# A paged-attention block reads its compression input in contiguous runs and takes its page numbers from SBUF

**Trace summary.** How to read it: one execution, slowest core, us unless ns; L and a number is a source line. 1 busy time by engine, 2 the same in 40 slices (tenths; PEclk the granted TensorE clock), 3 DMA queues, 4 the chain that set the end, 5 groups by cost and what they waited for, 6 DMA issues and landing times. The chain is left out here.

```text
span 3268.9 us, 49787 instructions
## 1 busy us (share of the span) xinstructions
PE 2742.4 (84%) x18609; PEld 2328.9 (71%) x18609; DVE 1302.6 (40%) x2405; ACT 733.8 (22%) x1077; POOL 138.2 (4%) x308
## 2 busy tenths in 40 slices
PE   6999998899947886677898954888998899879787
PEld 3999998889935765577898953456555665557587
DVE  3336996445612333445234610123222321225644
ACT  2333333323402221122133310011111110112331
POOL 1000000000040000000000030000000000000000
PEclk7999999999968998789798985999998999886889
DMA  5566897537889996384387667355435544513272
GB/s 160 184 203 222 313 331 259 199 123 282 300 280 377 398 395 241 106 296 167 139 304 267 213 175 268 114 192 184 157 121 187 184 142 135 188 66 111 85 256 78
DMA packets 260298, 686.66 MB, mean 210 GB/s; under 512 B 31781, under 2 KB 83789, under 8 KB 256523
## 3 DMA queue, kind: packets, MB, share of 16 engines
q1 hardware_dynamic: 216428, 420.10, 37.8%
q0 software_dynamic: 17312, 229.03, 19.6%
q10 hardware_dynamic: 26400, 35.46, 2.9%
HBM read 631.32 MB, written 250.80 MB: 270 GB/s over the span
## 5 line engine op out<-in xcount | busy, mean ns | idle before, releaser
L392 DVE TENSOR_TENSOR w_lo<-w,w_hi 128x2048 fp32r<-128x2048 f32 x180 | 412.7, 2301 | 422.8 <-ACT w_hi L333 401.5
L304 PE MATMUL zb<-xh,w_hi 128*128 128x320 f32 x1664 | 494.5, 310 | 33.0 <-ACT w_hi L329 20.7
L333 ACT CAST w_hi<-w 128x2048 fp32r<-128x2048 f32 x176 | 335.5, 1908 | 728.2 <-PE zb L304 220.3
L304 PE MATMUL zb<-xT_lo,w_hi 128*128 128x320 f32 x1664 | 492.6, 310 | 0.0
L304 PEld LDWEIGHTS zb<-xh,w_hi 128*128 128x128 f32 x1664 | 315.4, 190 | 34.3 <-ACT w_hi L329 20.8
L304 PEld LDWEIGHTS zb<-xT_lo,w_hi 128*128 128x128 f32 x1664 | 313.9, 189 | 0.2
L310 PE MATMUL zb<-xh,w_lo 128*128 128x320 f32 x1664 | 265.3, 311 | 17.0 <-DVE w_lo L392 17.0
L310 PEld LDWEIGHTS zb<-xh,w_lo 128*128 128x128 f32 x1664 | 252.1, 190 | 18.0 <-DVE w_lo L392 18.0
L304 PE MATMUL zc<-xh,w_hi 128*128 128x320 f32 x704 | 211.0, 314 | 22.3 <-ACT w_hi L333 15.1
L1796 PE MATMUL hb<-xtc,cmp_w 128*128 128x254 f32 x512 | 221.3, 606 | 6.7 <-issue 3.3
L1796 PE MATMUL m<-xtc,cmp_w 128*128 128x254 f32 x512 | 220.6, 605 | 0.0
(11 more groups left out here) (351 smaller groups left out, 3825.5 us busy)
## 6 DMA issues: line engine op xcount, KB each, us to landing
out<-in_cache_a_kv POOLq DMA_DIRECT2D x32, 4080.0 KB, 17.2
w<-in_w_in_even SPq DMA_DIRECT2D x104, 1024.0 KB, 6.0
ka<-in_cache_a_kv SPq DMA_DIRECT2D x24, 2048.0 KB, 19.9
va<-in_cache_a_kv SPq DMA_DIRECT2D x24, 2048.0 KB, 19.5
w<-in_w_in_odd SPq DMA_DIRECT2D x44, 1024.0 KB, 6.2
raw<-in_cache_c_kv SPq DMA_DIRECT2D x128, 256.0 KB, 2.6
sel<-in_cache_c_kv SPq DMA_DIRECT2D x128, 256.0 KB, 2.6
out<-in_cache_a_kv POOLq DMA_DIRECT2D x8, 4032.0 KB, 15.3
```

Source lines behind the costliest of these rows:

```text
L304: ins = pe.matmul(self.banks[c][:, 0:T], self.hi[:, q % 2, j, c * P:(c + 1) * P], x[:, q * self.kq + j, :], start=(q == 0 and j == 0 and m ...
L333: act.copy(self.hi[:, q % 2, :, :], self.wt[:, q % 4, :, :]).then_inc(self.hi_ready, 1)
L392: dve.tensor_tensor(self.lo[:, q, :, :], self.wt[:, q, :, :], self.hi[:, q % 2, :, :], ALU.subtract).then_inc(self.lo_ready, 1)
```

**Starting point.**

| what | us |
|---|---|
| median of 3 runs (3275.68 to 3283.25) | 3275.92 |
| the profiled execution | 3270.58 |
| its span, first to last instruction | 3268.9 |
| TensorE matmul busy in it | 2742.4 (84%) |
| VectorE, ScalarE busy in it | 1302.6, 733.8 |

**Task.**

```python
def compress(x, pos, w1, b1, w2):                  # CMP_BLK = 32, CMP_STRIDE = 16
    b, l = x.shape[:2]
    n_ch = l // CMP_STRIDE
    ch = x[:, :n_ch * CMP_STRIDE].reshape(b, n_ch, CMP_STRIDE, C_KV_HEADS, HEAD_DIM)
    blocks = jnp.concatenate([ch[:, :-1], ch[:, 1:]], axis=2) + pos[None, None, :, None, :]
    h = jax.nn.silu(jnp.einsum('bnlgd,lde->bnge', blocks, w1) + b1)
    return jnp.einsum('bnge,ed->bngd', h, w2)

def paged_past(i):
    return cache_c_kv[i][page_table].reshape(db, past, 4, C_KV_HEADS, HEAD_DIM)
```

**Modification.** Two things change in `block_sample_c`. The tile `xt` is laid out anew, [channel, block of 4, row within a stride of 16, stride number] in place of [channel, block of 4, row]. The copy out of PSUM does the reordering: it reads the bank with a step of 16 elements and writes runs of 8. The matmul of row `l` then reads two contiguous runs of 127 elements. And the page table is loaded into SBUF once (tile `pt`, 128 numbers), at the head of SyncE's program; each `load(b)` reads its 16 numbers from there into 16 registers, and `raw` and `sel` both use them.

```diff
@@ -1508,10 +1508,11 @@
         k.compress = cmp = Compress(k)
+        pt = k.sb("pt", [1, NB * NPG], I32)
         raw = k.sb("raw", [P, NPG, 2 * CKV])
         sel = k.sb("sel", [P, NPG, 2 * CKV])
         win = k.sb("win", [P, WIN // P, 2 * CKV])
-        xt = k.sb("xtc", [P, 4, PAST])
+        xt = k.sb("xtc", [P, 4, CS, PAST // CS])
@@ -1565,6 +1566,7 @@
             def _(sp):
+                sp.dma_start(pt[:, :], k.page_table.rearrange("b n -> (b n)").unsqueeze(0)).then_inc(pt_in, 16)
                 cmp.sync(sp)
@@ -1573,15 +1575,19 @@
+                sp.wait_ge(pt_in, 16)
+
                 def load(b, first=False):
+                    _, numbers = nc.values_load_multi_w_load_instructions(
+                        pt[0:1, bass.ds(b * NPG, NPG)], engines=[mybir.EngineType.SP], min_val=0, max_val=k.cache_c_kv.shape[0] - 1)
+
                     def pages(dst, sems, lo, hi, frees, free_at):
                         for pg in range(NPG):
                             n = pg * NPIECE // NPG
                             if not first and pg % (NPG // NPIECE) == 0:
                                 sp.wait_ge(frees, free_at(n))
                                 settle(sp, k)
-                            page = sp.value_load(k.page_table[bass.ds(b, 1), pg:pg + 1], min_val=0, max_val=k.cache_c_kv.shape[0] - 1)
-                            sp.dma_start(dst[:, pg, :], k.cache_c_kv[bass.ds(page, 1)].rearrange("a t c g d -> (a t) (c g d)")[:, lo:hi]
+                            sp.dma_start(dst[:, pg, :], k.cache_c_kv[bass.ds(numbers[pg], 1)].rearrange("a t c g d -> (a t) (c g d)")[:, lo:hi]
                                          ).then_inc(sems[n], 16)
@@ -1660,7 +1666,8 @@
-                    copy(xt[:, :, q * P:(q + 1) * P], bank[:, :].rearrange("p (c n) -> p c n", c=4)).then_inc(sem, 1)
+                    nq = P // CS
+                    copy(xt[:, :, :, q * nq:(q + 1) * nq], bank[:, :].rearrange("p (c n l) -> p c l n", c=4, l=CS)).then_inc(sem, 1)
@@ -1793,8 +1800,9 @@
                         for l in range(CB):
+                            n0 = l // CS
                             ins = pe.matmul((hb, m2)[i][:, 0:CG * NCS], cmp.w1[:, i, l, :],
-                                            xt[:, 2 * i:2 * i + 2, l:l + CS * (NCS - 1) + 1:CS], start=(l == 0), stop=(l == CB - 1))
+                                            xt[:, 2 * i:2 * i + 2, l % CS, n0:n0 + NCS], start=(l == 0), stop=(l == CB - 1))
```

**Forecast.** TensorE's matmuls were taken as the path, with SyncE's page-number queue nearly as late. 219.0 + 30.0 + 15.7 - 3.4 = 261.3 us saved gives 3009.3 profiled, 3015 for the median, range 2995 to 3060.

**After the run.** New time over old: 0.9162, so faster.

| kernel | median of the runs, us | profiled execution, us | span, us |
|---|---|---|---|
| before | 3279.59 (3275.68 to 3285.91, 4 runs) | 3270.58 | 3268.9 |
| changed | 3005.45 (2999.63 to 3010.26, 4 runs) | 3010.26 | 3008.7 |

The changed kernel takes 0.9162 of the time before (95% interval 0.9136 to 0.9187), 274 us less by the medians; 3015 was predicted, with a range of 2995 to 3060.

What follows compares the result with a forecast made beforehand.

Steps and rivals of the forecast that it cites:

- The operand: Compression matmuls, line 1796: contiguous instead of stepped reads take 16 runs of 64 records from 429 to 215 ns each, saving 219 us.
- The low clock at a run's start: Compression runs starting at clock 0.50 lose 1.7 us each; two batches taken, 3.4 us off the saving, bounds 0 and 14.
- The waits for pages: TensorE's waits for raw pages in the turns vanish: 30.0 us in the first batch and 15.7 us in the loop.
- The first batch's turns: With raw pages on time, the first batch's turns on TensorE take 14 us instead of 45.
- The page loads: SyncE's queue: 16 loads from SBUF at 0.46 us, with register steps about 10 us a batch, replace 54 us of DRAM loads.
- The issues: SyncE's queue: 32 page transfer issues of some 0.45 us each, 14 us a batch.
- SyncE alone as a bound: With only the matmuls made faster, SyncE's queue, 99 us of instructions, would hold a batch at about 100 us.
- The copies: Stepped copies out of PSUM cost zero; the rival, slower copies on ScalarE or both engines, up to 25 us, 3040, chance 0.14.

**Why the prediction was right.**

**The operand.** 16 runs by 13.69 us, 219 us, was forecast, and 219.0 measured. The step was rightly named: what settled it ahead of time was the same pace at two clocks beside two contiguous runs, and the experiment with the layout unchanged kept 27.44 us.

**The low clock at a run's start**, 3.4 us, was a term too many: all 16 runs took 13.71 or 13.78 us. It was right in mechanism; the kernel with the layout alone paid it, 15.4 to 16.1 us for six of its eight key runs, after waits for pages. Its condition, waits, went with the page numbers.

**The waits for pages**, 45.7 us: the turns lost 46.3. The first batch's turns took 13.39 us, 14 were forecast.

**The page loads** were priced at 16 x 0.46 = 7.4 us and about 10 us a batch. They are one load of 1.15 us and 5.2 us with its steps; this was a wrong picture (16 loads where there is one) in a term that nothing waits for. The issues, 14 us a batch in the forecast, take some 28, because two of them are held for 16 us beside GpSimd's copies; that too is covered.

**SyncE alone as a bound** was put at 99 to 100 us a batch. It is 108 to 113. This did not enter the sum, since both halves were changed, but it made the forecast for the layout alone 54 us too low. The start-to-start distance of the queue's own lines would have given it; adding lengths did not.

**The copies**: 0 was taken, with 25 us as the upper bound for ScalarE. 586 and 692 ns: nothing. The rule of the page Advanced Engine Details and Errata of the Trainium skill, section Memory Cachelines, on non-contiguous patterns in PSUM, is about matmuls. Copies on both engines read PSUM with a step of 64 bytes here at the pace of a contiguous read.

**What the sum lacked**: 10.6 us in the rest of the batches. The loop's rests took 37.3 to 38.8 us instead of 38.5 to 39.3, at a granted clock of 0.98 instead of 0.94 or 0.95 where they are shortest. With the pages from SBUF and the old layout they were as short. But the changed kernel's second profiled execution has 316.8 us of rests against 310.8, so some 6 of the 10.6 us come and go with the execution. Which instruction the low stretch falls on differs between kernels and between executions of one, and I did not find out by what rule.

**What was luck.** The profiled execution, 3010.26, lies 1 us from the forecast for it, 3009.3. Within the block 275.9 us were gained and 261.3 forecast; the 14.6 beyond the forecast are the 3.4 of the low clock, 0.6 of the turns and the 10.6 above. They were undone by 19.5 us lost ahead of the block, less 3.6 gained behind it, in code that is the same. In the median the forecast (3015) came out 10 us above (3005), which is on the side of those terms; it is also the size by which executions differ.

**What to carry to other kernels.**

A long run of float32 matmuls whose pace is the same at both clock levels is not bound by the array: look at the moving operand's step, and compare it with a contiguous run of the same shape in the same trace. When a producer's copy can do the reordering, try it there: here it cost nothing. Before making the first bound faster, take the second from start to start of its own repeating lines; the halves of this change gave an eighth and a fifth alone of what both gave together.

**What the runs showed of the hardware that was not expected.**

- A step of 4 elements (450 ns per record) reads slower than a step of 16 (429), and a step of 2 (227) is 5% slower than none (215).
- A register load takes 0.27 us for one number from SBUF and 1.15 us for 16. From DRAM it is 0.46 us for one and 1.76 for 16, beside a load of the table's pointer of 1.2 to 1.7 us, and single loads last up to 10 us.
- One untouched block of the program took 122.9 to 139.8 us in thirteen profiled executions, with TensorE's granted clock between 0.75 and 0.55 in it.
- Beside GpSimd's two 4 MB copies single issues of 256 KB transfers on SyncE's queue last 11 to 13 us, and the next one 2.8 to 3.3, where the median is 0.33; without the copies the longest takes 1.3.
